# One model block on one core: other engines and other places for five preparation steps of an f32 kernel

## The diff under test

- POOL makes T1 (two subtractions on 128x2x512) behind its last `piece_low(FFN, ...)`; DVE made it before.
- DVE makes the six extra sums in one piece in the order 2, 4, 3, ahead of `gate_times_up(0)`; the low parts of extra 4 are made ahead of `gate_conv(1)`, no longer behind it.
- POOL makes `last_low(0)` and the two low parts of extra 3 behind `second_low(0)`; DVE made them in turn 0. A new semaphore `t3_lo` tells PE, and product 7 of turn 0 waits for it.
- ACT casts the gate weights of turn n+1 in turn n, behind `keep_part` and ahead of `s2_cast(n+1)`; before it cast those of turn n+2 behind `s1_cast(n+1)`. For turn 1 the cast stands behind `y_cast(1)`; before it stood ahead of the loop.
- ACT issues the late rows' fetches for `late_rows(n - 3)` behind the casts of job n (before: `n - 2`), and what is left behind the last job; DVE takes the rows behind the adds j = 2, 7 and 12.

```diff
@@ POOL @@
+            for pair in range(2):
+                gp.wait_ge(norm_done, 8 + 2 * pair + 2)
+                gp.wait_ge(lo_done, 8)
+                nc.gpsimd.tensor_tensor(t1_raw(pair), block_of(0, 1, pair), block_of(0, 0, pair), ALU.subtract
+                                        ).then_inc(t1_made, 1)
...
             second_low(0)
+            gp.wait_ge(s34_hi, 1)
+            nc.gpsimd.tensor_tensor(WL[3][:, :], seven_raw(0)[0][:, :], WH[3][:, :].bitcast(f32), ALU.subtract
+                                    ).then_inc(s34_lo, 1)
+            for pair in range(2):
+                gp.wait_ge(extra_hi, 7 + pair)
+                nc.gpsimd.tensor_tensor(extra(EXL, 1, pair), extra(EX_RAW, 1, pair),
+                                        extra(EXH, 1, pair).bitcast(f32), ALU.subtract).then_inc(t3_lo, 1)
@@ PE @@
                 if n == 0:
-                    pe.wait_ge(extra_lo, 8)
+                    pe.wait_ge(t3_lo, 2)
@@ ACT, ahead of and in the loop of seven products @@
-            gate_cast(1)
...
                 else:
+                    gate_cast(n + 1)
                     s2_cast(n + 1)
...
                     s1_cast(n + 1)
-                    if n + 2 < SEVENS:
-                        gate_cast(n + 2)
@@ ACT, the jobs @@
                 row_cast(2 * n + 1)
-                if n > 2:
-                    for i in late_rows(n - 2):
+                if n > 3:
+                    for i in late_rows(n - 3):
                         if i + 2 < LATE_ROWS:
                             load_late(i + 2)
-            for i in late_rows(len(JOBS) - 2):
-                if i + 2 < LATE_ROWS:
-                    load_late(i + 2)
+            for job in (len(JOBS) - 3, len(JOBS) - 2):
+                for i in late_rows(job):
+                    if i + 2 < LATE_ROWS:
+                        load_late(i + 2)
@@ DVE @@
-            first_sums()
             dve.wait_ge(act_read, 44)
             gate_conv(0)
-            dve.wait_ge(pool_low, pool_lows(FFN, 15))
-            dve.wait_ge(tiles, FFN_TILE)
-            extra_sums(2)
+            extra_sums()
             gate_times_up(0)
-            extra_sums(4)
-            extra_sums(3)
             extra_low(0, 0, 1)
             extra_low(0, 1, 2)
             y_low(0)
             t1_low(0, 3)
             t1_low(1, 4)
             sum_low(0)
+            extra_low(2, 0, 5)
+            extra_low(2, 1, 6)
             dve.wait_ge(act_read, 48)
             gate_conv(1)
-            extra_low(2, 0, 5)
-            extra_low(2, 1, 6)
...
-                last_low(n)
+                if n:
+                    last_low(n)
...
-                if n == 0:
-                    extra_low(1, 0, 7)
-                    extra_low(1, 1, 8)
...
-                if j in (3, 8, 13, 15) and (3, 8, 13, 15).index(j) < len(rows):
-                    late_row(rows[(3, 8, 13, 15).index(j)])
+                if j in (2, 7, 12, 15) and (2, 7, 12, 15).index(j) < len(rows):
+                    late_row(rows[(2, 7, 12, 15).index(j)])
```

More of the change, by code:

```diff
@@ L298, in build @@
         f_conv, f_silu, f_mul, f_hi, f_lo = (sem(n) for n in ("f_conv", "f_silu", "f_mul", "f_hi", "f_lo"))
+        t1_made = sem("t1_made")
         gate_in = [sem(f"gate_in{n}") for n in range(2)]
@@ L302, in build @@
             sem(n) for n in ("gate_hi", "gate_lo", "sums_made", "s2_hi", "s2_lo", "s1_hi", "s1_lo", "s34_hi", "s34_lo"))
-        t1_made, extra_made, extra_hi, extra_lo = (
-            sem(n) for n in ("t1_made", "extra_made", "extra_hi", "extra_lo"))
+        extra_made, extra_hi, extra_lo, t3_lo = (
+            sem(n) for n in ("extra_made", "extra_hi", "extra_lo", "t3_lo"))
         part_kept, part_added = sem("part_kept"), sem("part_added")
@@ L2264, in _, with extra_sums @@
             apply(FFN, 16 - STAT_AT[FFN])
-            def first_sums():
+            def extra_sums():
                 dve.wait_ge(norm_done, 16)
                 dve.wait_ge(lo_done, dve_lows(FFN, 15))
-                for pair in range(2):
-                    nc.vector.tensor_tensor(t1_raw(pair), block_of(0, 1, pair), block_of(0, 0, pair), ALU.subtract
-                                            ).then_inc(t1_made, 1)
-            def extra_sums(n):
-                for pair in range(2):
-                    if n == 2:
-                        dve.wait_ge(t1_made, pair + 1)
-                        left, right = block_of(1, 1, pair), t1_raw(pair)
-                    elif n == 4:
-                        dve.wait_ge(extra_made, made(2, pair))
-                        left, right = block_of(1, 0, pair), extra(EX_RAW, 0, pair)
-                    else:
-                        left, right = block_of(1, 1, pair), block_of(0, 1, pair)
-                    nc.vector.tensor_tensor(extra(EX_RAW, n - 2, pair), left, right, ALU.subtract).then_inc(extra_made, 1)
+                dve.wait_ge(pool_low, pool_lows(FFN, 15))
+                dve.wait_ge(tiles, FFN_TILE)
+                for n, left, right in ((0, lambda p: block_of(1, 1, p), t1_raw),
+                                       (2, lambda p: block_of(1, 0, p), lambda p: extra(EX_RAW, 0, p)),
+                                       (1, lambda p: block_of(1, 1, p), lambda p: block_of(0, 1, p))):
+                    for pair in range(2):
+                        if n == 0:
+                            dve.wait_ge(t1_made, pair + 1)
+                        if n == 2:
+                            dve.wait_ge(extra_made, made(2, pair))
+                        nc.vector.tensor_tensor(extra(EX_RAW, n, pair), left(pair), right(pair), ALU.subtract
+                                                ).then_inc(extra_made, 1)
             def extra_low(n, pair, cast):
```

1 line of the change is left out of this document (added).

## The program it belongs to

```python
h = rmsnorm(x, norm_ffn_g[l])
g = dwconv(jnp.einsum("bsd,df->bsf", h, w_gate[l]), conv_ffn_w[l])   # 3 taps over positions
v = jnp.einsum("bsd,df->bsf", h, w_up[l])                            # 2816 columns
x = x + jnp.einsum("bsf,fd->bsd", jax.nn.silu(g) * v, w_down[l])
...
shift, scale, gate = jnp.split(c_act @ ada_w[l] + ada_b[l], 3, axis=-1)
h = modulate(rmsnorm_2(x, norm_g[l]), shift, scale)
```

## Where the time went without the edit

| | before |
|---|---|
| median of 3 runs | 2018.04 us |
| time of the profiled execution | 2018.38 us |
| its span | 2016.6 us |
| PE busy | 1991.8 us, 99% |
| DVE busy | 1305.7 us, 65% |
| ACT busy | 696.0 us, 35% |
| POOL busy | 905.3 us, 45% |
| granted clock of PE, mean | 0.994 |

### Profiler output for the unedited kernel

One profiled execution on the slowest core, in us unless ns is written; L12 is line 12 of the kernel. 1 busy time (PEld: TensorE's weight loads), 2 busy tenths in 40 slices (PEclk: granted clock), 3 DMA queues, 4 the chain that ended last, 5 costly groups with the idle time before them and its releaser, 6 DMA issues.

```text
span 2016.6 us, 23834 instructions
## 1 busy us (share of the span) xinstructions
PE 1991.8 (99%) x9084; PEld 1639.4 (81%) x9084; DVE 1305.7 (65%) x1847; ACT 696.0 (35%) x1161; POOL 905.3 (45%) x572
## 2 busy tenths in 40 slices
PE   9999999999999999999999999999999999999998
PEld 7888887788888888788788888888888878777887
DVE  6999777967767665777675452453464480497556
ACT  6323434533333332211254122122122271598112
POOL 4678825644544534554374132132132273364633
PEclk9999999999999999999999999999999999999999
DMA  4231113244444444554111111111111111000202
GB/s 157 77 115 40 46 52 115 94 140 142 136 132 145 141 146 158 196 172 142 52 43 63 42 63 42 42 62 42 42 63 42 42 41 59 11 33 22 74 11 84
DMA packets 54806, 167.55 MB, mean 83 GB/s; under 512 B 6944, under 2 KB 12208, under 8 KB 54704
## 3 DMA queue, kind: packets, MB, share of 16 engines
q1 hardware_dynamic: 42128, 127.94, 18.7%
q10 hardware_dynamic: 12576, 38.23, 5.7%
HBM read 148.30 MB, written 21.00 MB: 84 GB/s over the span
## 4 chain that ended last, share of the span: by engine, by line
PE 88%; DVE 4%; ACT 3%; POOL 2%; issue 1%; DMA 0%; POOLq 0%; DVEq 0%; SPq 0%; ACTq 0%
PE psum L923 20%; PE psum L924 20%; PE psum L925 20%; PE psum L1098 6%; PE psum L1100 6%; PE psum L1099 6%; POOL temp L718 2%; ACT probs L1929 1%; PE psum L990 1%; PE psum L991 1%; PE psum L1329 1%; PE psum L992 1%; PE psum L1313 1%; PE psum L1049 1%; PE psum L1051 1%
## 5 line engine op out<-in xcount | busy, mean ns | idle before, releaser
L683 POOL TENSOR_TENSOR w_lo<-w_raw,w_hi 128x1024 fp32r<-128x1024 f32 x131 | 337.0, 2586 | 536.6 <-ACT w_hi L1429 531.2
L923 PE MATMUL psum<-norm_hi,w_hi 128*128 128x512 f32 (+1 forms) x1200 | 464.8, 387 | 0.0
L924 PE MATMUL psum<-norm_lo,w_hi 128*128 128x512 f32 (+1 forms) x1200 | 463.5, 386 | 0.0
L925 PE MATMUL psum<-norm_hi,w_lo 128*128 128x512 f32 (+1 forms) x1200 | 463.5, 386 | 0.0
L923 PEld LDWEIGHTS psum<-norm_hi,w_hi 128*128 128x128 f32 x1200 | 225.4, 188 | 46.1 <-issue 0.2
L925 PEld LDWEIGHTS psum<-norm_hi,w_lo 128*128 128x128 f32 x1200 | 225.4, 188 | 45.5
L924 PEld LDWEIGHTS psum<-norm_lo,w_hi 128*128 128x128 f32 x1200 | 225.4, 188 | 45.4 <-issue 0.2
L2065 DVE SCALAR_TENSOR_TENSOR stream<-psum,mods,stream 128x512 f32<-128x512 f32 x160 | 119.8, 751 | 172.1 <-PE psum L925 172.1
L1429 ACT CAST w_hi<-w_raw 128x1024 fp32r<-128x1024 f32 x114 | 115.9, 1047 | 220.1 <-PE psum L925 104.8
L2412 DVE TENSOR_TENSOR stream<-psum,stream 128x512 f32<-128x512 f32 x176 | 119.2, 688 | 65.6 <-PE psum L925 65.3
L2153 DVE SCALAR_TENSOR_TENSOR psum<-glu,vec,psum 128x1024 f32<-128x1024 f32 x116 | 149.6, 1290 | 4.1
(11 more groups left out here) (310 smaller groups left out, 4096.5 us busy)
## 6 DMA issues: line engine op xcount, KB each, us to landing
w_raw<-in_slabs SPq DMA_DIRECT2D x155, 512.0 KB, 3.3
ada_raw<-in_ada ACTq DMA_DIRECT2D x18, 1024.0 KB, 5.0
temp<-in_ada ACTq DMA_DIRECT2D x28, 512.0 KB, 4.3
spare_raw<-in_slabs SPq DMA_DIRECT2D x20, 512.0 KB, 4.0
ffn_y_scratch<-ffn_y SPq DMA_DIRECT2D x18, 512.0 KB, 5.0
sum_raw<-ffn_y_scratch SPq DMA_DIRECT2D x5, 1024.0 KB, 6.9
stream<-in_x SPq DMA_DIRECT2D x8, 512.0 KB, 9.4
stream_scratch<-stream SPq DMA_DIRECT2D x8, 512.0 KB, 2.8
```

Source lines behind the costliest of these rows:

```text
L683: nc.gpsimd.tensor_tensor(WL[place][:, :], RAW[at % 2][:, :], WH[place][:, :].bitcast(f32), ALU.subtract).then_inc(slab_ready, 1)
L923: nc.tensor.matmul(dst, wh, xh, start=n == 0, stop=False)
L924: nc.tensor.matmul(dst, wh, xl, start=False, stop=False)
L925: last = nc.tensor.matmul(dst, wl, xh, start=False, stop=n == len(terms) - 1)
```

## Measured

Change in run time: +3.5%.

After the change the kernel takes 2089.56 us (median of four runs, 2087.77 to 2091.86) against 2018.21 for the kernel before (2017.88 to 2019.31, a fourth run taken with it): a ratio of 1.0353, 95% interval 1.0335 to 1.0371, so 3.5% slower. The forecast was 2100 with a range of 2062 to 2116; 2089.56 lies inside the forecast's own range (2088 to 2110), but near its lower end (2088), and not every term came out as it was worked out.

What follows compares the result with a forecast made beforehand. PE bounds the kernel, busy 1991.8 of 2016.6 us. 2018.4 + 33 (late rows) + 10.5 (job 1) + 9.6 (clock) + 3.2 (ahead of loop) + 26 (loop) = 2100.7; from the median 2100 us, range 2062 to 2116, own range 2088 to 2110.

Steps and rivals of the forecast that it cites:

- Late rows, jobs 3 to 7: Ends of jobs 3 to 7: fetch behind a cast awaiting the job's end delays PE 6.6 us each, 33 for five.
- C+1.0: Jobs 3 to 7: second cast starts some 1.0 us after the first cast C (job end), and the fetch leaves with it.
- the longer course: Jobs 3 to 7: each late row waits for POOL's subtraction to end, at C+5.9, and ends at C+7.1; delay 6.6 us.
- Job 1: End of job 1: row 2's fetch behind job 4's casts makes job 2's tile 1 13.7 us late against 3.2, +10.5.
- PE's clock: Behind the six new stalls: matmuls at 1.2 instead of 2.4 GHz cost 1.6 us each, +9.6; bounds 0 and 15.
- The loop: Turns 2 to 19: a ring from silu to silu takes 1.45 us longer than PE's turn of 19.03, +26.
- the loop has room: Rival for the loop: POOL and DVE overlap better or the close order falls otherwise; no +26, 2074 us; chance 0.25.
- Ahead of the loop: Turns 0 and 1: turn 0's wait ends, but turn 1's product 3 waits 5.7 instead of 2.5 us; +3.2.
- what the change saves is real: Turn 0: T1, `last_low(0)` and two extra lows leave DVE, PE's add comes in time, and the 2.54 us wait ends.
- The wait of turn 1: Ahead of product 3 of turn 1: PE waits 5.7 us for the last add, with slow matmuls behind it.
- HAM oscillation: Rival at the six stalls: clock cost twice 1.6 us each, with the loop at its upper bound; 2119 us; chance 0.11.

## Review

### Why the prediction was right in sign, and where its terms missed

**Late rows, jobs 3 to 7: right in mechanism, a fifth too large.** Predicted 33 (five times 6.6), measured 27.9: five stalls of 6.20, 3.90, 6.20, 3.90 and 6.20, and 0.3 us each by which PE's gap is shorter than its delay. Two steps failed. The fetch does not go out with the second cast at C+1.0 but right behind the first, as the 883.47 next to 883.38 and 884.33 shows: in these rows the issue did not stay for the casts ahead of it to be carried out, only for what they wait for. And POOL does not always win: a row that lands at C+3.3 (916.62 for a cast at 913.31) runs before POOL's second subtraction, which is due at about C+3.45, one at C+3.8 (887.17 for 883.38) behind it. I had given all five the longer course. The rule that I had drawn on, the Trainium skill, SBUF — State Buffer, section "SBUF: two separate sides", the port pair as an exclusive lock for a whole instruction, agrees with the runs: the row that meets POOL ends 1.1 us behind POOL's instruction, and its 3.07 falls to 1.23 when POOL stays away.

**Job 1: right.** Predicted 13.7 us late for job 2 and +10.5 against before; measured a gap of 13.10, 13.4 late, +10.1. From the cast C of slab row 7 the sum had the weights at C+11.1 and PE going on at C+14.9; in the trace they are at C+10.8 and C+14.4 (835.13 and 838.78 for a cast at 824.35).

**PE's clock: right.** Predicted 9.6 for six stalls. The jobs are 52.3 us over their plain 21.76 each (before 3.3); 41.3 of it is gap and drain, so 11.0 is clock, 1.8 a stall where the sum had 1.6. (That 1.6 had been read as eight matmuls of 0.63 behind the 2.54 us wait; they are seven and one of 0.57.) The table by stretches (length, busy us of each engine, granted clock, DMA share, GB/s) shows it as PEclk, the column behind POOL's:

```profile
880.00:884.00 4.00, 4.00 (x19) 3.33 (x18) 0.00 (x0) 0.62 (x1) 0.00 (x0) 1.00 0.00 0
890.90:895.00 4.10, 4.10 (x11) 3.23 (x12) 2.53 (x4) 1.80 (x2) 3.17 (x2) 0.56 1.01 388
895.00:900.00 5.00, 5.00 (x24) 4.13 (x23) 3.61 (x6) 0.00 (x0) 1.57 (x1) 1.00 0.19 75
```

Full ahead of a stall and again 4 us behind it, about half in between, that is the level of 1.2 GHz.

**The loop: right in mechanism, mis-sized.** Predicted 1.45 us a turn and +26, measured 0.90 and +16.2. The legs by the prediction's own marks, from silu at s: the second sum ends at s+10.3 (614.21 + 2.16 - 606.09) for s+10.6 and `sum_low` at s+15.4 (619.31 + 2.20) for s+15.9; the rest is the same 4.6. Two terms a few tenths too long each, and in a ring every tenth counts eighteen times. The waits ahead of product 3 are 0.62 us and not 1 to 2. The rival "the loop has room", to which I had given 0.25, is ruled out.

**Ahead of the loop: wrong in a step.** I had written that "what the change saves is real" and that the 2.54 us wait of turn 0 ends. It did not: PE waits 0.68 and 3.19 us there and then the clock falls too.

```profile
371.27 4.56 DVE L2303 TENSOR_TENSOR norm_lo<-stream,norm_hi 128x1024 fp32r<-128x1024 f32 x2
...
371.53 3.22 POOL L848 TENSOR_TENSOR w_lo<-w_raw,w_hi 128x1024 fp32r<-128x1024 f32 x1 [0.15 <-ACT w_hi L1672]
...
375.33 6.09 POOL L852 TENSOR_TENSOR sum_lo<-sum_raw,sum_hi 128x1024 fp32r<-128x1024 f32 x2 [0.59 <-ACT sum_hi L1645]
...
375.75 3.41 DVE L2351 TENSOR_TENSOR w_lo<-w_raw,w_hi 128x1024 fp32r<-128x1024 f32 x1
...
379.09 4.55 DVE L2298 TENSOR_TENSOR sum_lo<-sum_raw,sum_hi 128x1024 fp32r<-128x1024 f32 x2
...
383.57 1.27 DVE L2312 TENSOR_SCALAR psum<-temp,vec 128x1024 f32<-128x1024 f32 x1
...
392.15 2.00 DVE L2386 TENSOR_TENSOR temp<-psum,temp 128x512 f32<-128x512 f32 x3
...
393.61 0.80 PE L1112 MATMUL psum<-sum_hi,w_hi 128*128 128x512 f32 x1 [3.19 <-DVE temp L2386]
```

The step that failed is the start of `gate_conv(1)`. The prediction put it at 380.6, which is 5.9 us behind the start of turn 0 (374.69 in the kernel before); measured it is 10.6 behind it (383.57 for 372.94). Three stretched instructions ahead of it make up the 4.7 us between: T1's second low part takes 3.42 instead of 1.21 beside POOL's low part of s34 (the two are the pair of 4.56 in the fence), `sum_low(0)` 3.41 instead of 1.21 beside POOL's T3 pair, and T2's pair 4.55 for the 4.19 of the sum. I had given a price for standing beside POOL to the pair alone, and nothing to the two ahead of it. The adds, of which PE waits for the second, then start at 392.15, where they stood at 392.25 before, although the turn began 1.75 us earlier: counted from its start they are 1.65 later. From the conv to PE's restart it is 10.0 us (383.57 to 393.61); with the conv at 5.9 it would by this estimate have been 15.9, just in time for product 7 at 16.5 (391.17 - 374.69). The wait of turn 1, on the other hand, was sized at 5.7 and is 3.15, with no slow matmuls behind it. Together +6.2 instead of +3.2.

In sum: predicted 53.1 for the jobs with their clock, 3.2 and 26; measured 49.0, 6.2 and 16.2, and -1.75 ahead of the loop that belongs to nobody. The miss ahead of the loop went the other way from the two larger ones and brought the total 3.0 us nearer to the forecast: that much of the nearness is luck.

### What to carry to other kernels

Before moving a transfer's issue to another place in an engine's stream, read what the instructions ahead of it there wait for: a fetch behind a cast that waits for the end of a job is a fetch at the end of the job, however early its own conditions are met. Moving work from DVE to POOL saved nothing here, where the two then ran side by side; count the stretched neighbour, not the work that left. And where a chain closes from turn to turn, its slack is the sum over the ring: add up every leg, the waits of issues included, before taking a step out of its place.

### What the runs showed of the hardware

- DVE and POOL, side by side on such subtractions of on-chip data, stretched each other by up to the length of the other's instruction: DVE's pair took 2.35 us alone, 4.55 beside one, 6.74 beside two of POOL; POOL's sum 1.29 alone and 2.16 beside DVE.
- An issue of a transfer that stands behind two casts in ACT's stream left 0.09 us behind the start of the first (883.47 for 883.38) and 0.86 ahead of the start of the second (884.33).
- The clock fell behind all six job stalls, from 3.90 to 13.10 us, and so it did behind every wait of 3.6 us or more in the loop and in jobs 0 to 9 of the fourteen profiled executions, 27 with these six. It did not behind the waits of 0.6 or 1.3 us a turn. Between 2.46 and 3.19 us it went both ways: the same stretches of these executions have 20 such waits, and it fell behind 13 of them. It fell, for example, behind 2.48, 2.54, 2.90 and 3.19 and did not behind 2.46, 2.54, 2.90, 3.01 and 3.15, and in the changed kernel the 3.19 is turn 0's and the 3.15 turn 1's. So for a wait of about 3 us these runs do not say which way it goes. The prediction had put beside its own sum, as a rival, the rule of the Trainium skill, TensorE: Matmul & The Clock Gate, "HAM oscillation", that long gaps throw the clock back each time; for the six gaps of 3.9 us and more the runs agree, but the price per gap was 1.8 us (11.0 by six), not the rival's 3.2.
